# The hand-written order of a hybrid decoder step on one core, rewritten from the sixth projection item on

## The chip, the core and the metric

One core of one Trainium2 chip runs the whole kernel. The metric is the device time of one execution in microseconds (us). TensorE (PE), VectorE (DVE), ScalarE (ACT), GpSimd (POOL) and SyncE (SP) each run their own queue of instructions; they meet through semaphores only.

## What is computed

One decoder layer over 256 prompt rows and 8 decoding rows (264 columns in all, model width 1024), with three token mixers side by side, in float32. Cut to its core:

```python
h = rms_norm(x, norm1_w) * (1 + sc1) + sh1          # sc, sh, g: six parts of silu(c) @ ada_w + ada_b
u_pool, q_a, k_a, v_a, q_d, k_d, v_d, z, b_raw, a_raw = split(h @ w_in)
y_pool = pool_mixer(u_pool, ...)                    # windows 2, 4, 8, 16
y_att = moba_attention(rms(q_a), k_all, v_all)      # prompt: causal, 8 heads; decoding: 8 x 1024 cached rows
y_dn = rms(gated_delta_rule(conv(q_d), conv(k_d), conv(v_d), g, beta, S0)) * silu(z)
x = x + g1 * (concat(y_pool, y_att, y_dn) @ w_out)
h2 = rms_norm(x, norm2_w) * (1 + sc2) + sh2
x = x + g2 * ((silu(h2 @ w_gate) * (h2 @ w_up)) @ w_down)
```

A decoding row keeps the three best of its four cached blocks of 256 keys. The outputs also hold the new keys and values, the pooling and convolution tails and the delta states.

## The kernel before

**One order for three engines.** The middle of the kernel, from the first projection to the first output products, is a list of steps written out by hand, `ORDER` (lines 86 to 90). TensorE (lines 842 to 844), VectorE (1439 to 1441) and ScalarE (1744 to 1746) each walk through this list and run their own part of a step, if they have one. So the list fixes the sequence on each engine; what stands between two steps on one engine need not stand between them on another. GpSimd has a sequence of its own (1884 to 1991), which the list does not touch.

**The ring.** The list also fixes the order of the loads (lines 92 to 102). `W n` loads and projects a block of two column groups of w_in (1 MB). `A n` loads two halves of ada_w (1 MB each) and forms four groups of the modulation. `K n` loads four cached key pages (1 MB in four transfers) and `V n` twice four value pages. SyncE issues the loads in this order into a ring of five slots; the load of a turn waits until the item five turns before it is used up (lines 259 and 2036). Seven items lie outside the ring, in tiles that are free by then, and are put in at fixed turns (lines 2008 to 2016): the first half of value 0 five turns behind the last projection item, into hT, once that item's products are done; others behind K13, K14 and K15. The page numbers of an item are read into registers right before its wait (lines 265 to 267).

**The steps.** The names in the list:

- `K` (VectorE, lines 1055 to 1072): a product of 128x2048 keys with the query's broadcast row, then a reduction. 16 items, two for each decoding row.
- `TI`, `L`, `M`, `N`: the inversion of the delta rule's triangular matrices in six levels. L: TensorE products, copied by ScalarE (P1). M: TensorE products, subtracted by VectorE. N: TensorE transposes, copied by ScalarE. GpSimd prepares each level's masked matrix (1898 to 1906).
- `S`, `T`, `O` (head 0 to 7 of the prompt's attention): scores, masked by VectorE and exponentiated by ScalarE; normalised by VectorE, transposed by TensorE, copied by ScalarE; output product, of which VectorE takes every second. The copy of T2 waits for O0 (line 1584).
- `A`, `B`: modulation products, copied by ScalarE; B transposes the copy, VectorE reduces it.
- `KROW`, `VROW`, `KR`, `VR`, `TAILS`: transposes of new keys, values and tails for output.
- `UA`, `UB`, `UC`, `UD`: values, states and outputs of the delta rule; `XB`, `XC`: its decoding step; `XD`: its norm.
- `OQ`, `OWN`, `DMAX`, `DEXP`: choice of blocks and weights of the cached pages. `V` (lines 778 to 790, 1370 to 1379): page values times weights on TensorE, masked by VectorE; `F`, `VE`, `VT`: their sums and turn.
- `MX`, `MW`, `MD`: the mixed rows and the output weights split into two parts each; `PA`: the four output blocks that are begun early, over the four chunks that are not attention.
- `Z n` (lines 357 to 367): n products of the identity that nobody reads, on TensorE.

```python
            def idle(n):
                b = min((b for b in range(8) if b not in open_banks), key=lambda b: opened_at[b])
                keep_awake(b, n)
```

A filler waits for its bank to be free like any product. DNORM (10) and XC (9) contain fillers too. Behind the list TensorE finishes the output blocks and streams w_gate, w_up and w_down in three-product form.

Of the kernel before, what the change touches and what calls it, by code (L numbers as in the profile page):

```python
# [35 lines left out]
def build(nc, x_prompt, x_sample, cache_k, cache_v, state_pool, state_conv, state_delta, page_table,  # L36
# [21 lines left out]
    GC = GH * DV // P  # L58
# [24 lines left out]

    ORDER = ("W1 W2 QS W7 K0 CEXT W8 K1 QSUM W9 K2 QNORM W10 BA CONV AB W3 DSUM K3 Z6 W4 DNORM KSUM K4 GN W5 K5 GC "
# [3 lines left out]
             "XD MX MW0 V5 V6 MW1 PA0 V7 VE PA1 PA2 VT PA3 MD").split()  # L90
    ORDER = [(st.rstrip("0123456789"), int("0" + st.lstrip("ABCDEFGHIJKLMNOPQRSTUVWXYZ"))) for st in ORDER]
    for st, n in ORDER:
        if st == "W":
# [7 lines left out]

    win_order = [n for st, n in ORDER if st == "W"]

# [5 lines left out]
    MIXED_FIRST = [c for c in range(DC) if not PCH <= c < PCH + AC]  # L109
    LATE = [n for n in range(2 * DC // 4, 6 * DC // 4) if ("A", n) not in ORDER]  # L110
    for i in range(DFF // IW):
# [12 lines left out]
    with ctx:  # L124
# [26 lines left out]
        S2 = sb("S2", [P, GC, DV])  # L151
# [70 lines left out]
        S1 = tmp("S1", [P, GC, DV])  # L222
# [64 lines left out]

        EARLY = sum(st == "MW" for st, n in ORDER)
        part_free = {}
# [44 lines left out]
        def _(pe):  # L334
# [506 lines left out]
            }  # L841
            for st, n in ORDER:
                if st in go:
# [1256 lines left out]
```

How the kernel before makes its waits and increments, by code:

```python
        def load_pages(eng, item, part):  # L261
            kind, (q, hf) = item
            first = q * NPG + hf * PGI
            pages = [eng.value_load(table[0:1, first + k:first + k + 1], min_val=0, max_val=NPHYS - 1) for k in part]
            if item in before:
                eng.wait_ge(*released[before[item]])
            s = place[item][0]
            for k, page in zip(part, pages):
                eng.dma_start(place_of[s][:, k * AW:(k + 1) * AW],
                              (cache_k if kind == "k" else cache_v)[0, bass.ds(page, 1)].rearrange("o t h d -> (o t) (h d)"))\
                   .then_inc(slot_full[s], 16)
# [8 lines left out]
        def arrived(eng, item):  # L281
            eng.wait_ge(slot_full[place[item][0]], full_count(item))
            return place_of[place[item][0]]
# [17 lines left out]
        def full(eng, name):  # L302
            b, n = filled[name]
            eng.wait_ge(bank_full[b], n)
            return bank[b]
# [13 lines left out]
            def chain(ins):  # L320
                n[0] += 1
                ins.then_inc(s, 1)
                eng.wait_ge(s, n[0])
# [13 lines left out]
            def opened(name, b, readers=1):  # L337
                if frees[b]:
                    pe.wait_ge(bank_free[b], frees[b])
                open_banks.add(b)
                opened_at[b] = len(filled)
                fills[b] += 1
                frees[b] += readers
                assert name not in filled, name
                filled[name] = (b, fills[b])
                freed_by[name] = frees[b]
                return bank[b]
```

## Time and profile before

| | |
|---|---|
| median of 3 runs | 554.95 us (554.78 to 556.34) |
| the profiled execution | 554.2 us, of it the span from first to last instruction 552.4 |
| mean granted TensorE clock | 0.943 |
| busy: TensorE, VectorE, ScalarE, GpSimd | 501.7, 330.2, 171.6, 85.6 us |
| TensorE busy in the last 15 of 40 slices | 9 tenths or more of each |
| HBM | 113.04 MB read, 2.99 MB written |

In the timelines a row is: start, length in us, engine, line, operation, what it writes and reads, how many instructions were merged; in brackets the idle time before it and what ended it. A float32 product shows as two instructions. SPq is SyncE's queue, where the loads are issued. Lines 355, 946 and 1571 are helpers, so the tiles tell which step a row is: `hT,ring` a projection, `ring,cT` a modulation product, `mats` the inversion, `prod` and `s_all` the key items, `smpT` the attention, `ident` alone a filler.

### The profile page before, as it was taken

How to read it: one execution, taken by the hardware profiler on the slowest of the kernel's cores; microseconds unless marked ns; L12 is line 12 of the kernel's file. 1: busy time of each engine (PE TensorE's matmuls, PEld its weight loads, DVE VectorE, ACT ScalarE, POOL GpSimd, SP SyncE). 2: the span in 40 equal slices, each digit the busy share in tenths (PEclk: the TensorE clock that was granted, in tenths of full speed). 3: DMA queues.
4: the chain of work that ended last, by engine and by line, in shares of the span. 5: the costliest groups of instructions: out<-in, count | busy, mean ns of one | idle time of the engine just before them, and what ended most of it. 6: DMA issues, size and time to landing. Idle time of an engine off the chain costs nothing.

```text
span 552.4 us, 9724 instructions
## 1 busy us (share of the span) xinstructions
PE 501.7 (91%) x3667; PEld 416.6 (75%) x3667; DVE 330.2 (60%) x511; ACT 171.6 (31%) x252; POOL 85.6 (15%) x150
## 2 busy tenths in 40 slices
PE   6979999998899878697993699999999999999997
PEld 4557776776778756464941279799999999999996
DVE  2542388469768868877545447656656456644531
ACT  2301211722014523320204124564343343424330
POOL 6810000000123727735020000000000000000000
PEclk9999998999599979888997689999999999999999
DMA  9996495367127996977768897968465554555100
GB/s 295 336 313 239 135 283 173 137 166 249 44 75 244 323 362 202 366 263 244 232 213 293 276 297 237 297 192 262 154 199 182 181 201 134 173 171 188 63 10 30
DMA packets 98916, 116.49 MB, mean 211 GB/s; under 512 B 6301, under 2 KB 81262, under 8 KB 98854
## 3 DMA queue, kind: packets, MB, share of 16 engines
q1 hardware_dynamic: 96674, 110.71, 61.6%
q0 software_dynamic: 1744, 4.04, 2.5%
q10 hardware_dynamic: 452, 1.13, 0.6%
q8 instruction: 29, 0.48, 0.3%
q14 instruction: 17, 0.14, 0.1%
HBM read 113.04 MB, written 2.99 MB: 210 GB/s over the span
## 4 chain that ended last, share of the span: by engine, by line
PE 70%; DVE 15%; DMA 6%; ACT 3%; issue 3%; SPq 3%; ACTq 1%; DVEq 0%
PE bank L355 66%; DMA ring<-in_ada_w_dram 4%; DVE prod L946 3%; DVE s_all L1066 3%; SPq L270 1%; SPq L265 1%; DVE mats L946 1%; DVE cv L1149 1%; PE bank L411 1%; DMA ring<-in_cache_k_dram 1%; DMA ring<-in_cache_v_dram 1%; DVE smpT L946 1%; DVE cv L1151 0%; PE bank L913 0%; DVE smpT L1091 0%
## 5 line engine op out<-in xcount | busy, mean ns | idle before, releaser
L355 PE MATMUL bank<-a_hi,w_part 128*128 128x264 f32 x832 | 154.9, 287 | 1.0 <-DVE a_lo L1474 0.7
L355 PEld LDWEIGHTS bank<-a_hi,w_part 128*128 128x128 f32 x832 | 130.5, 190 | 4.8 <-issue 4.2
L946 DVE TENSOR_TENSOR w_part<-ring,w_part 128x2048 fp32r<-128x2048 f32 (+1 forms) x36 | 80.3, 2232 | 76.6 <-ACT w_part L1726 76.5
L355 PE MATMUL bank<-a_lo,w_part 128*128 128x264 f32 x416 | 118.8, 285 | 0.0
L1726 ACT ACTIVATE w_part<-ring 128x2048 fp32r<-128x2048 f32 (+1 forms) x36 | 67.2, 1869 | 70.9 <-PE bank L355 69.0
L355 PE MATMUL bank<-hT,ring 128*128 128x264 f32 x352 | 84.7, 400 | 0.2 <-ACT proj L1565 0.2
L355 PEld LDWEIGHTS bank<-a_lo,w_part 128*128 128x128 f32 x416 | 79.3, 191 | 0.1
L355 PEld LDWEIGHTS bank<-hT,ring 128*128 128x128 f32 x352 | 68.1, 196 | 14.6 <-issue 2.8
L355 PE MATMUL bank<-hid_hi,w_part 128*128 128x264 f32 x352 | 64.9, 285 | 0.0
L355 PEld LDWEIGHTS bank<-hid_hi,w_part 128*128 128x128 f32 x352 | 54.5, 188 | 0.1
L355 PE MATMUL bank<-hid_lo,w_part 128*128 128x264 f32 x176 | 49.7, 282 | 0.0
L946 DVE TENSOR_TENSOR prod<-ring,vql 128x2048 f32<-128x2048 f32 x16 | 37.7, 2357 | 8.3 <-DMA ring<-in_cache_k_dram 4.7
L1066 DVE TENSOR_REDUCE s_all<-prod 128x32 f32<-128x2048 f32 x16 | 36.6, 2286 | 0.6
L1565 ACT ACTIVATE proj<-bank 128x264 f32<-128x264 f32 x22 | 8.6, 389 | 83.1 <-PE bank L355 83.0
L355 PEld LDWEIGHTS bank<-hid_lo,w_part 128*128 128x128 f32 x176 | 33.1, 188 | 0.0
L355 PE MATMUL bank<-ring,cT 128*32 128x256 f32 x384 | 29.6, 455 | 3.9 <-DMA ring<-in_ada_w_dram 3.9
L355 PEld LDWEIGHTS bank<-mats 128*128 128x128 f32 x192 | 23.4, 199 | 3.5 <-issue 2.6
L355 PE MATMUL bank<-mats 128*128 128x128 f32 x192 | 25.0, 287 | 0.4 <-ACTq L1675 0.4
L355 PE MATMUL bank<-ring,prod 128*32 128x512 f32 x88 | 13.9, 736 | 12.5 <-DMA ring<-in_cache_v_dram 12.5
L355 PEld LDWEIGHTS bank<-ring,cT 128*32 128x32 f32 x384 | 12.6, 126 | 16.6 <-issue 7.5
L355 PE MATMUL bank<-ident 128*128 128x128 f32 x140 | 20.2, 299 | 2.2 <-POOLq L1807 1.9
L1905 POOL TENSOR_TENSOR mats<-mats,vql 128x512 f32<-128x512 f32 x12 | 15.8, 1336 | 35.8 <-PE bank L355 26.4
(357 smaller groups left out, 589.5 us busy)
## 6 DMA issues: line engine op xcount, KB each, us to landing
ring<-in_ada_w_dram SPq DMA_DIRECT2D x24, 1024.0 KB, 10.4
ring<-in_cache_k_dram SPq DMA_DIRECT2D x64, 256.0 KB, 3.6
ring<-in_w_in_dram SPq DMA_DIRECT2D x11, 1024.0 KB, 5.4
ring<-in_cache_v_dram SPq DMA_DIRECT2D x44, 256.0 KB, 3.2
ring<-in_w_gate_dram SPq DMA_DIRECT2D x11, 1024.0 KB, 5.2
ring<-in_w_up_dram SPq DMA_DIRECT2D x11, 1024.0 KB, 5.1
ring<-in_w_down_dram SPq DMA_DIRECT2D x8, 1024.0 KB, 5.2
ring<-in_w_down_dram SPq DMA_DIRECT2D x4, 768.0 KB, 4.9
```

Source lines behind the costliest of these rows:

```text
L265: pages = [eng.value_load(table[0:1, first + k:first + k + 1], min_val=0, max_val=NPHYS - 1) for k in part]
L270: eng.dma_start(place_of[s][:, k * AW:(k + 1) * AW], (cache_k if kind == "k" else cache_v)[0, bass.ds(page, 1)].rearrange("o t h d -> (o t ...
L355: return pe.matmul(out, lhsT, rhs, start=start, stop=stop, skip_group_check=True)
L411: pe.transpose(b[:, r * P:(r + 1) * P], x_nat[:, r, c * P:(c + 1) * P], ident[:, :])
L946: return v.tensor_tensor(out, a, b_, op)
L1066: ins = v.tensor_reduce(s_all[:, :].rearrange("p (n q h) -> p n q h", n=NPG, q=NS)[:, hf * PGI:(hf + 1) * PGI, q, :], prod[:, :].rearrange ...
L1149: v.scalar_tensor_tensor(out=cv[:, c, back:T], in0=proj[:, CV0 + c, 0:T - back], scalar=cw(i, c), in1=cv[:, c, back:T], op0=ALU.mult, op1= ...
L1565: freed(a.activation(proj[:, j, :], b[:, 0:NT], ACT.Copy), f"proj{j}")
L1726: inc(a.activation(w_hi[:, n % PARTS, 0:c], arrived(a, item)[:, 0:c], ACT.Copy), "w_high")
L1905: g.tensor_tensor(BT[:, n, :, :], MT[:, n, :, :], lvl[:, s, :].unsqueeze(1).to_broadcast([P, GH, P]), ALU.mult).then_inc(sem("BT"), 1)
```

## The change

Only the list is rewritten, from the steps behind K3 on:

```diff
-    ORDER = ("W1 W2 QS W7 K0 CEXT W8 K1 QSUM W9 K2 QNORM W10 BA CONV AB W3 DSUM K3 Z6 W4 DNORM KSUM K4 GN W5 K5 GC "
-             "GBC KNORM ROWS KK KR W6 K6 VR TI A4 W0 K7 KROW L1 K8 M1 VROW N1 L2 K9 M2 N2 K10 TAILS L3 S0 M3 N3 B4 T0 "
-             "K11 A5 L4 S1 M4 N4 B5 S2 L5 T1 O0 T2 A6 K12 S3 B6 M5 O1 S4 A7 T3 O2 K13 N5 S5 B7 T4 O3 A8 K14 L6 OQ M6 "
-             "S6 B8 UA T5 O4 A9 K15 B9 O5 POOL XB OWN S7 UB DMAX XC Z3 UC Z15 T6 T7 DEXP O6 O7 UD V0 V1 V2 V3 F0 V4 "
-             "XD MX MW0 V5 V6 MW1 PA0 V7 VE PA1 PA2 VT PA3 MD").split()
+    ORDER = ("W1 W2 QS W7 K0 CEXT W8 K1 QSUM W9 K2 QNORM W10 BA CONV AB W3 DSUM K3 W4 DNORM KSUM K4 GN W5 K5 GC GBC "
+             "KNORM ROWS KK KR K6 W6 Z3 VR K7 TI A4 KROW L1 K8 M1 W0 N1 K9 L2 VROW M2 N2 L3 TAILS K10 S0 M3 B4 Z3 N3 "
+             "T0 A5 K11 L4 S1 M4 B5 N4 S2 L5 T1 A6 T2 K12 S3 B6 M5 O0 O1 S4 O2 A7 T3 K13 N5 B7 Z3 S5 T4 O3 A8 OQ K14 "
+             "L6 B8 M6 S6 UA O4 T5 K15 A9 B9 Z3 O5 Z6 POOL UB XB OWN DMAX S7 XC UC Z6 T6 T7 DEXP O6 UD V0 O7 V1 V2 V3 "
+             "XD MX F0 V4 MW0 V5 V6 MW1 PA0 PA1 V7 VE VT PA2 PA3 MD").split()
```

By engine this is:

- SyncE's turns change from `W5 K5 W6 K6 A4 W0 K7 K8 K9 K10 K11 A5 A6 K12` to `W5 K5 K6 W6 K7 A4 K8 W0 K9 K10 A5 K11 A6 K12`, and at the end from `K14 A9 K15` to `K14 K15 A9`. The load of the delta states stays behind W6, the first value half stays five turns behind W0, so in front of K11.
- VectorE: the key items keep their places among the steps down to K13. B7 goes before S5, OQ before K14, B8 before M6, UB before XB, XD and MX before V4, the take of O7 behind V0.
- ScalarE: W0 behind L1, L3 before TAILS, A6 before T2, DMAX before S7.
- TensorE: W0 goes from in front of KROW to between M1 and N1, VROW behind L2, L3 before TAILS, B4 before N3, B5 before N4, A6 before T2, O0 behind M5, B7 before S5, B8 before M6, UB before XB, O7 behind V0, XD before F0, PA1 before V7, VT before PA2.
- Fillers: Z6 behind DSUM, Z3 before UC and Z15 behind UC (24 in all) become Z3 behind W6, Z3 behind B4, Z3 behind B7, Z3 behind B9, Z6 before POOL and Z6 behind UC (24).

## Rows read from the trace of the kernel before

**Rows 1.** Page, chain by engine; and the chain in order of time (start, us)

```profile
PE 70%; DVE 15%; DMA 6%; ACT 3%; issue 3%; SPq 3%; ACTq 1%; DVEq 0%
...
326.20 25.27 PE bank L355 x224
```

**Rows 2.** Page, costliest groups: count, busy us, mean ns, idle before

```profile
L946 DVE TENSOR_TENSOR prod<-ring,vql 128x2048 f32<-128x2048 f32 x16 | 37.7, 2357 | 8.3 <-DMA ring<-in_cache_k_dram 4.7
...
L1066 DVE TENSOR_REDUCE s_all<-prod 128x32 f32<-128x2048 f32 x16 | 36.6, 2286 | 0.6
```

**Rows 3.** Waits from 160 to 262 us: total us, times, longest

```profile
DVE smpT L946 <- PE bank L355: 6.1, 4, 5.1
DVE prod L946 <- DMA ring<-in_cache_k_dram: 4.7, 1, 4.7
DVE modT L983 <- PE bank L397: 4.4, 3, 1.9
...
DVE mixT L1096 <- PE bank L355: 2.8, 2, 2.5
```

**Rows 4.** Timeline of SyncE's queue, 100 to 350 us

```profile
160.36 15.81 SPq L270 DMA_DIRECT2D ring<-in_cache_k_dram  x16
179.38 2.03 SPq L270 DMA_DIRECT2D hT<-in_cache_v_dram  x4
...
186.09 9.49 SPq L2046 DMA_DIRECT2D ring<-in_ada_w_dram  x4
```

**Rows 5.** Timeline of TensorE, 108 to 352 us

```profile
109.19 7.36 PE L355 MATMUL bank<-hT,ring 128*128 128x264 f32 x32 [0.20 <-ACT proj L1565]
...
163.97 7.39 PE L355 MATMUL bank<-hT,ring 128*128 128x264 f32 x32
...
172.07 4.01 PE L355 MATMUL bank<-mats 128*128 128x128 f32 x32
...
176.80 0.66 PE L642 MATMUL bank<-ident,mats 128*128 128x128 f32 x4
...
198.53 1.93 PE L355 MATMUL bank<-ring,cT 128*32 128x256 f32 x16 [0.99 <-DMA ring<-in_ada_w_dram]
...
257.75 1.11 PE L355 MATMUL bank<-pdT,poolw 64*64 64x264 f32 x8 [1.07 <-DVE pdT L1133]
```

**Rows 6.** Value phase: timelines of SyncE's queue and of TensorE

```profile
296.63 14.77 SPq L270 DMA_DIRECT2D ring<-in_cache_v_dram  x16
...
315.46 1.94 PE L355 MATMUL bank<-ring,prod 128*32 128x512 f32 x8 [3.04 <-DMA ring<-in_cache_v_dram]
```

**Rows 7.** Timeline of VectorE, 108 to 262 us

```profile
161.34 0.68 DVE L1051 COPY nat<-bank 8x512 f32<-8x512 f32 x1
166.71 2.29 DVE L946 TENSOR_TENSOR prod<-ring,vql 128x2048 f32<-128x2048 f32 x1 [4.69 <-DMA ring<-in_cache_k_dram]
...
176.00 1.52 DVE L946 TENSOR_TENSOR mats<-mats,bank 128x512 f32<-128x512 f32 x2
...
182.39 1.52 DVE L946 TENSOR_TENSOR mats<-mats,bank 128x512 f32<-128x512 f32 x2
...
204.25 0.56 DVE L946 TENSOR_TENSOR smpT<-bank,cmask 128x384 f32<-128x384 f32 x1 [5.06 <-PE bank L355]
```

**Rows 8.** Windows: us, busy PE, PEld, DVE, ACT, POOL, PEclk, DMA, GB/s

```profile
136.00:140.00 4.00, 0.00 (x0) 0.00 (x0) 3.40 (x7) 1.11 (x5) 0.00 (x0) 0.67 0.83 267
...
144.00:148.00 4.00, 4.00 (x23) 3.85 (x22) 3.44 (x8) 0.00 (x0) 0.22 (x1) 0.50 0.23 68
...
212.00:216.00 4.00, 2.72 (x30) 1.74 (x34) 3.96 (x6) 2.67 (x8) 3.76 (x5) 1.00 0.05 15
```

**Rows 9.** Timelines in front of the page weights: TensorE and VectorE

```profile
270.44 3.62 PE L355 MATMUL bank<-ident 128*128 128x128 f32 x30
...
273.09 0.24 DVE L1359 TENSOR_SCALAR diags<-ident,blocks 64x64 f32<-64x64 f32 x1
...
274.64 2.00 PE L355 MATMUL bank<-diags,w_ab 64*128 64x64 f32 x16
```

## The prediction

> **What bounds the kernel now.** I read the chain of waits first. TensorE holds 70% of it, VectorE 15%, transfers 6% [rows 1]. The order is rewritten only between about 107 and 326 us, and from 326.20 on TensorE streams the output and feed-forward products at 25.27 / 224 = 0.113 us each [rows 1]. That part is the same in both kernels, so the question is how much earlier it begins. Before 326 three queues hand the lead to each other, and I read them one by one in the timelines.
>
> VectorE works through sixteen key items of 2.36 + 2.29 = 4.65 us [rows 2] with the delta and attention steps between them. In 160 to 262 us it waits 4.7 us for one key transfer, 6.1 for score products (5.1 of it once), 4.4 for modulation transposes and 2.8 for attention outputs [rows 3]. That is 18.0 us, and a new order can reach nothing larger there.
>
> SyncE issues every ring load in stream order. A load waits for the item five turns ahead of it to be used up. After the projection of item 6 it issues K7 to K10 in one piece, 15.81 us [rows 4]; then the first value half at 179.38, and only at 186.09 the modulation loads of A5. The second is read at 198.53, after a wait of TensorE for it [rows 4, 5].
>
> From 296.63 on SyncE issues four value items in 14.77 us: 1.9 us for the four issues of an item and 4.3 us from item to item, the rest being the reading of page numbers. TensorE waits 3.04 us for the last of them at 315.46 [rows 6]. So the value phase is a chain of page issues that starts when TensorE frees the slot of the second half of value 2.
>
> **The change, part by part** (times are those of the profiled execution, 552.4 us of span, 554.2 in all, 0.75 under the median of 554.95).
>
> *K6 and K7 ahead, W0 behind M1.* With the new turns K7's load follows the product of K4 and leaves near 127 us instead of 160.36. VectorE then begins K7 when the row copy ends, 161.34 + 0.68 = 162.05, not 166.71 [rows 7]: -4.65 us, the whole transfer wait. K8 follows K7 by 4.65; its slot (K6's) is free at 158.7, so it is landed at 166.7. The subtraction M1 comes at 171.35 for 176.00. But W0's 7.39 us of products [rows 5] move from before L1 to behind M1. L1 begins at 165.35 (before, 172.07) and L1 with M1 takes 4.0 us, so W0 runs 169.3 to 176.7 and N1 begins at 176.7, where it began at 176.80 [rows 5]. VectorE has finished K9 at 177.6 and finds M2 not before 181.9 (before, 182.39 [rows 7]). A new wait of 4.2 us takes the place of the one removed, and of the 4.65 us only 0.5 stays. W0's own load leaves at 160.8 and must be there at 169.3; each us later than that adds one.
>
> *A5 no longer behind the key items.* K7 and K8 are issued before W0, so SyncE issues K9 and K10 at 164.4 and 168.7 and A5's two loads at 170.7 and 171.1, not 186.09 [rows 4]. Behind them the first value half waits for W0's end (it lies in hT), 176.7; with 2.4 us of page reading and 2.0 of issue it delays K11 to 183.5, which is due at 193: covered, by about 4 us. The waits of TensorE for A5 go. B4 is moved ahead of N3, so its modulation transposes are ready when VectorE reaches them (1.24 us of the 4.4), so K11 starts at 193.0 and ends at 197.6. A5 runs 193.6 to 195.5 (before, 198.53 + 1.93 = 200.46 [rows 5]), then L4, then S1 at 198.3. The mask of S1 comes at 198.35 for 204.25 [rows 7]: -5.9 us. The 5.1 us wait [rows 3] is nearly gone.
>
> *The stretch from S1 to the pooling.* B5, B7 and B8 move before N4, S5 and M6: VectorE no longer waits for them. A6 moves before T2 on ScalarE, because T2's copy must now wait for O0, which moves behind M5: T2's copy comes at 212.5, and behind it on ScalarE stand S3's exponentials, which are due at 212.9, so nothing is late. The wait of 2.5 us (part of the 2.8) before the output copy of O3 shrinks, K14 starts behind it, and OQ's 0.9 us fills a wait for M6. In sum VectorE loses 4.7 + 5.1 + 4.4 + 2.5 = 16.7 us of waits and gains 4.2 (M2) and 0.6 (UA): -11.9 us when TensorE reaches the pooling products, at 257.75 now [rows 5]. The bounds are 0, if every wait comes back elsewhere, and -16.7.
>
> *The clock.* At 136 to 140 TensorE was idle and the granted clock fell from 1.00 to 0.67, then stood at 0.50 (1.2 GHz) for some 13 us although TensorE was busy [rows 8]. Yet at 212 to 216, busy 2.72 of 4 us, it stayed at 1.00 [rows 8]. My walk above has every product at 2.4 GHz; a gap of about 3.5 us stays in front of T4. I take 1.5 us for this, between 0 and the 6.5 us that 13 us at half rate cost: **-10.4 us** there.
>
> *Fillers.* 24 before and 24 after, at 3.62 / 15 = 0.24 us each [rows 9]. The fifteen in front of T6 ran from 270.44 to 274.06, and the weights of the page products, ready at 273.33, were read at 274.64 [rows 9]. With the three behind XC gone (0.7) and six in place of the fifteen, that step waits for VectorE only: **-2.0 us** (bounds 0 and -2.2). Six before the pooling products cover the wait of 1.07 us there [rows 5], at a cost of 0.35. UB before XB, the page exponentials before S7, O7 behind V0: each engine does the same work before value 2, nothing.
>
> *Value phase.* SyncE's own line in the new order (eleven page items from K14 at 216 on, 4.3 us apart, with the short loads) is ready for value 5 at 265, while TensorE frees its slot at about 273: the phase keeps its length of 29 us and shifts. XD and MX now stand before value 4 on VectorE, and value 4's masking waits for both. In my walk it ends 15 us after TensorE frees value 5's slot, and its bank is first wanted by value 6, whose transfer lands at 17: hidden, though narrowly; if it is late by 3 us it costs 1, and no load hangs on it. PA1 before V7 fills the 3.04 us wait for the last value half [rows 6]: 12 products at 0.113 us are 1.36 us, up to twice that at the low clock. They leave the path behind V7: **-1.4 us** (0 to -2.7).
>
> Sum: 10.4 + 2.0 + 1.4 = 13.8 us less, 554.2 - 13.8 = 540.4 for an execution like the profiled one, and with 0.75 for the median 541.2; I say 541.
>
> **The rivals.**
>
> *The engines' waits come back (0.23).* TensorE at 1.2 GHz through the attention and delta stretch, 206 to 235 us in my walk, where I count some 25 us of its work and only K13, K14 and the masks beside it to hide it; or W0 landing late between M1 and N1. For it: the clock was low in much of this stretch before, and the 1 MB loads of A5 were slow. Against it: TensorE is denser now and fewer loads crowd together. It gives back 5 to 10 us: 546 to 552.
>
> *Nothing comes out (0.07).* N1 does stay where it was; if what follows also keeps its place, because K11 behind the value half is late by the 5 us that the early A5 brings, only the fillers' share is left and lost again in the new wait of T2 for O0: 553.3 to 556.6.
>
> *Slower (0.06).* The six fillers behind DSUM are removed. They stood in the gap that ends when W4's products begin at 109.19 [rows 5]. If the clock falls there, TensorE, busy from 109.2 to 135.4, does this work at half rate. The whole stretch low costs 26 us less the 4.8 us that it idles behind: 21 us, against 13.8 gained, 562. It turns the sign from about 19 us of low work on; 13 us, as after 140, would only cost 6.5. Against it speaks that the gap is 1.8 us and the row at 212 shows such a one outlived.
> By the Trainium skill (TensorE: Matmul & The Clock Gate, part 1) the low clock is the default and activity releases it; this names the same danger and would also read the whole removal of cover as a loss. The drop behind 136 us agrees, the row at 212 us does not.
>
> *The forecast (0.64).* 536 to 546.
>
> **How the numbers follow.** Faster by over 0.3% (1.7 us, about what a measurement of this kernel can tell): the forecast and the first rival, 0.87. Same 0.07, slower 0.06. The far bounds of the three terms, 16.7 + 2.2 + 2.7 = 21.6 us, would give 533.4; the range reaches from 536, which leaves out only that all of it comes at once, to 552.5, the end of the first rival; outside lie the last two rivals and a small part of the low side, some 0.17.
>
> **What the profile of after would show.** VectorE's K7 at 162 without a transfer wait; N1 still near 177 and a new wait of about 4 us before M2; A5's loads near 171 and TensorE's A5 near 194; S1's mask near 198; pooling products near 247, page weights near 262; V7's second half still waiting for its transfer, near 302; the output products begun near 312. The forecast is wrong if K11 or W0 is waited for as a transfer, if the granted clock is 0.5 after 109, or if SyncE and not TensorE sets when value 5 is issued.

## The result, and the profile after

| | before | after |
|---|---|---|
| median | 555.64 us (4 runs, 554.78 to 556.92) | 549.64 us (4 runs, 548.25 to 550.52) |
| profiled execution, its span | 554.2, 552.4 | 550.52, 548.7 |
| mean granted clock | 0.943 | 0.947 |

The ratio of after to before is 0.987 [0.983, 0.990]: faster by about 7 us (6.0 between the medians of the table) where 13.8 were forecast. The same kernel measured again beside other runs gave 0.982 [0.978, 0.986], so the gain is 7 to 10 us. 549.6 lies in the predicted range and in the span of the first rival (546 to 552), not in that of the forecast (536 to 546).

**One correction before the traces are compared.** Here "before" and "after" stand for the two kernels, and the other names for the runs below. The code ahead of the change is the same in all of them, and VectorE's product of K6 comes 23.94 or 23.95 us behind K5's in every trace but one (w0_back_row, see there). Yet it begins at 156.16 us in the trace of before and at 157.4 to 161.2 in the sixteen others. The execution on which the prediction was worked out was an early one. So all stages below are counted from K6's product.

How far do stages counted so repeat? after and its repetition agree within 0.03 us at nearly all stages up to the pooling. But other kernels whose code is that of after up to a stage show more: tail_back, changed only behind value 3, stands 0.4 us later at S1's mask and 0.7 at S2, S5 and the pooling, and both_moves, changed only behind S1, 1.1 later at S1, because K11's keys came late there. So differences under about 0.7 us are not read as effects, unless many traces repeat them. w0_back, its repetition and both_moves were profiled in slow executions, over 1% longer than others of the same kernel; of them only what lies up to the pooling products is read.

| us behind K6 | before | after | difference | again | forecast |
|---|---|---|---|---|---|
| mask of S1 | 48.09 | 41.87 | -6.2 | -6.2 | -5.9 |
| mask of S2 | 53.12 | 47.83 | -5.3 | -5.3 | |
| mask of S5 | 74.55 | 70.67 | -3.9 | -3.9 | |
| pooling products | 101.59 | 94.43 | -7.2 | -7.1 | -10.4 |
| page weights read | 118.48 | 110.47 | -8.0 | -7.9 | -12.4 |
| value 5 issued | 130.40 | 123.42 | -7.0 | -6.9 | -12.4 |
| value 6 issued | 140.47 | 133.29 | -7.2 | -6.8 | -12.4 |
| first square sums of the second norm | 176.02 | 169.46 | -6.6 | -7.6 | -13.8 |

Value 5 is the prediction's name for the two halves issued at 286.56 us in before; the four of 296.63 in [rows 6] are those of values 6 and 7. In after value 5 is issued at 282.49, when TensorE frees the slot (SyncE waits 6.0 us for it), as forecast.

Page after, the chain by engine, against [rows 1]:

```profile
PE 71%; DVE 15%; SPq 3%; DMA 3%; ACT 3%; issue 3%; ACTq 1%; DVEq 0%
```

Waits from 160 to 262 us, against [rows 3]:

```profile
DVE mats L946 <- PE bank L355: 2.9, 1, 2.9
DVE smpT L946 <- PE bank L355: 2.6, 3, 1.1
DVE mixT L1096 <- PE bank L355: 2.3, 1, 2.3
```

The 4.7 us for K7's transfer are gone, those for the modulation transposes too, of the 6.1 for scores 2.6 are left. A new wait of 2.9 us stands before M2. Transfers went from 6% of the chain to 3%.

SyncE's queue, against [rows 4] and [rows 6]:

```profile
167.51 7.17 SPq L270 DMA_DIRECT2D ring<-in_cache_k_dram  x8
174.73 1.49 SPq L2046 DMA_DIRECT2D ring<-in_ada_w_dram  x2
...
186.10 1.91 SPq L270 DMA_DIRECT2D ring<-in_cache_k_dram  x4
...
292.36 14.88 SPq L270 DMA_DIRECT2D ring<-in_cache_v_dram  x16
```

K9 and K10 and, right behind them, A5's two loads, 14.3 us earlier behind K6 than in [rows 4]; then K11, 27.0 us behind K6 (forecast 27.3); VectorE doesn't wait for it in this trace. The last row is the same page-reading chain as before.

VectorE, against [rows 7]; and TensorE, against [rows 5, 6]:

```profile
165.05 2.29 DVE L946 TENSOR_TENSOR prod<-ring,vql 128x2048 f32<-128x2048 f32 x1 [0.21 <-DVE nat L1051]
...
184.22 1.52 DVE L946 TENSOR_TENSOR mats<-mats,bank 128x512 f32<-128x512 f32 x2 [2.89 <-PE bank L355]
...
200.94 0.56 DVE L946 TENSOR_TENSOR smpT<-bank,cmask 128x384 f32<-128x384 f32 x1 [0.95 <-PE bank L355]
...
202.18 1.54 DVE L1085 TENSOR_SCALAR st<-st 128x2 f32<-128x2 f32 x1
...
206.90 0.56 DVE L946 TENSOR_TENSOR smpT<-bank,cmask 128x384 f32<-128x384 f32 x1 [1.08 <-PE bank L355]
...
234.06 0.42 DVE L1096 COPY mixT<-bank 128x256 f32<-128x256 f32 x1 [2.27 <-PE bank L355]
```

```profile
171.74 7.29 PE L355 MATMUL bank<-hT,ring 128*128 128x264 f32 x32
178.86 1.04 PE L642 MATMUL bank<-ident,mats 128*128 128x128 f32 x8
...
211.35 3.30 PE L355 MATMUL bank<-ring,cT 128*32 128x256 f32 x32
...
231.94 0.61 PE L568 MATMUL bank<-ident,smpT 128*128 128x128 f32 x3 [4.37 <-DVE smpT L1091]
...
253.50 1.11 PE L355 MATMUL bank<-pdT,poolw 64*64 64x264 f32 x8 [0.50 <-DVE pdT L1133]
...
269.54 2.10 PE L355 MATMUL bank<-diags,w_ab 64*128 64x64 f32 x16
...
312.22 1.93 PE L355 MATMUL bank<-ring,prod 128*32 128x512 f32 x8 [3.72 <-DMA ring<-in_cache_v_dram]
```

K7 without a transfer wait, M2's wait, S1's mask 0.95 us after VectorE is free: as forecast. Then comes what was not: a VectorE operation on 128x2 elements that takes 1.54 us (line 1085, 0.17 elsewhere), a wait at S2, 2.27 us before O3's copy. TensorE stands still for 4.37 us before T4, and A6's products take 3.30 us where 1.93 is the length at full clock. GpSimd and ScalarE at the same places:

```profile
201.18 2.50 POOL L1905 TENSOR_TENSOR mats<-mats,vql 128x512 f32<-128x512 f32 x2
...
219.45 0.49 ACT L1591 ACTIVATE smpT<-bank 128x384 f32<-128x384 f32 x1 [4.15 <-PE bank L355]
```

GpSimd's level product ends at 203.68, VectorE's slow operation at 203.72. T2's copy on ScalarE waits 4.15 us for O0. Windows of after (columns as in [rows 8]):

```profile
212.00:216.00 4.00, 4.00 (x35) 1.93 (x27) 3.97 (x2) 0.92 (x2) 3.70 (x5) 0.60 0.42 116
232.00:236.00 4.00, 4.00 (x31) 2.00 (x35) 1.91 (x4) 0.66 (x3) 0.00 (x0) 0.57 0.70 228
264.00:268.00 4.00, 3.66 (x39) 3.41 (x38) 2.28 (x12) 1.20 (x7) 0.00 (x0) 0.80 0.84 249
```

The granted clock fell behind the gap before T1 (2.17 us), behind that before T4, and among the small products and fillers around UC. At UC it is not the order that decides. tail_back's rows are those of after within 0.05 us from 252 us on, until UC's six fillers (two instructions each):

```profile
265.85 2.48 PE L355 MATMUL bank<-ident 128*128 128x128 f32 x12
...
265.81 1.60 PE L355 MATMUL bank<-ident 128*128 128x128 f32 x12
```

The first is after's, at a clock of 0.59 (window 266 to 268), the second tail_back's, at 1.00.

### The profile page after: what moved, and what is told of

Its sections match the earlier page's. It is cut to its first block, busy times and chain, and to the rows that moved or that the text cites. A ratio compares the mean times of both kernels' runs of the same rounds, so it can differ in the third digit from the quotient of the medians.

```text
span 548.7 us, 9724 instructions
## 1 busy us (share of the span) xinstructions
PE 497.9 (91%) x3667; PEld 416.2 (76%) x3667; DVE 333.7 (61%) x511; ACT 171.5 (31%) x252; POOL 84.9 (15%) x150
## 4 chain that ended last, share of the span: by engine, by line
PE 71%; DVE 15%; SPq 3%; DMA 3%; ACT 3%; issue 3%; ACTq 1%; DVEq 0%
PE bank L355 66%; DVE prod L946 3%; DVE s_all L1066 3%; DMA ring<-in_ada_w_dram 2%; SPq L270 2%; SPq L265 2%; DVE mats L946 1%; DVE cv L1149 1%; DMA ring<-in_cache_v_dram 1%; DVE st L1085 1%; PE bank L411 1%; DVE smpT L946 1%; DVE cv L1151 0%; PE bank L913 0%; PE bank L568 0%
## 5 line engine op out<-in xcount | busy, mean ns | idle before, releaser
L946 DVE TENSOR_TENSOR prod<-ring,vql 128x2048 f32<-128x2048 f32 x16 | 39.2, 2451 | 3.8 <-ACTq L1609 2.9
L355 PE MATMUL bank<-ring,cT 128*32 128x256 f32 x384 | 28.2, 440 | 3.9 <-DMA ring<-in_ada_w_dram 3.9
L355 PE MATMUL bank<-ring,prod 128*32 128x512 f32 x88 | 14.2, 749 | 13.8 <-DMA ring<-in_cache_v_dram 13.8
L355 PE MATMUL bank<-ident 128*128 128x128 f32 x140 | 22.5, 317 | 2.2 <-POOLq L1807 1.9
L355 PEld LDWEIGHTS bank<-ring,cT 128*32 128x32 f32 x384 | 12.4, 123 | 15.1 <-issue 6.0
L355 PEld LDWEIGHTS bank<-ident 128*128 128x128 f32 x140 | 20.3, 223 | 3.3 <-POOLq L1807 1.9
```

Of the source, the lines that this page charges most:

```text
L355: return pe.matmul(out, lhsT, rhs, start=start, stop=stop, skip_group_check=True)
L946: return v.tensor_tensor(out, a, b_, op)
```

## The experiments

Every kernel is timed against the kernel before on its own chip; the stages are us behind K6.

| kernel | ratio to before, 95% | S1 | S2 | pooling | weights | value 6 |
|---|---|---|---|---|---|---|
| before | 1 | 48.09 | 53.12 | 101.59 | 118.48 | 140.47 |
| after | 0.987 [0.983, 0.990] | 41.87 | 47.83 | 94.43 | 110.47 | 133.29 |
| after_repeat | 0.982 [0.978, 0.986] | 41.88 | 47.84 | 94.45 | 110.63 | 133.63 |
| front_only | 0.992 [0.989, 0.995] | 42.38 | 51.30 | 99.71 | 116.60 | 138.90 |
| back_only | 0.995 [0.992, 0.998] | 48.15 | 52.74 | 98.52 | 114.70 | 138.06 |
| undo_t2 | 0.980 [0.976, 0.985] | 41.82 | 47.78 | 94.35 | 110.42 | 133.20 |
| fill_gaps | 0.987 [0.982, 0.993] | 42.14 | 48.10 | 96.04 | 111.68 | 133.93 |
| b_back | 0.990 [0.985, 0.995] | 42.35 | 50.50 | 94.90 | 110.05 | 132.81 |
| w0_back | 0.992 [0.989, 0.994] | 48.10 | 52.69 | 99.39 | | |
| w0_back_again | 0.989 [0.984, 0.995] | 48.17 | 52.76 | 99.40 | | |
| w0_back_row | 0.988 [0.983, 0.993] | 43.37 | 49.33 | 95.93 | 111.99 | 135.05 |
| w0_only | 0.997 [0.994, 0.999] | 45.14 | 53.11 | 100.24 | 117.13 | 139.09 |
| both_moves | 0.982 [0.978, 0.987] | 42.94 | 48.76 | 96.81 | | |
| tail_back | 0.990 [0.987, 0.994] | 42.30 | 48.51 | 95.16 | 110.31 | 133.24 |
| level_first | 0.985 [0.981, 0.990] | 41.79 | 46.38 | 93.31 | 113.56 | 136.85 |
| k14_fill | 0.982 [0.978, 0.986] | 42.11 | 48.22 | 93.22 | 108.37 | 131.09 |
| k14_fill_level | 0.980 [0.975, 0.985] | 41.73 | 46.32 | 90.51 | 105.66 | 128.76 |

An interval is 3 to 5 us wide, so a us or two is read from the stages, not from the times. In w0_back_row K6's product itself comes 0.94 us early; counted from K5's product like the others its stages are 42.4, 48.4, 95.0, 111.1 and 134.1.

**Front or back.** front_only is the new list up to K11 and the old one behind it, back_only the reverse.

```diff
 front_only: ... B4 Z3 N3 T0 A5 K11 | L4 S1 M4 N4 B5 S2 L5 T1 O0 T2 A6 K12 ...
 back_only:  ... N3 B4 T0 K11 A5    | L4 S1 M4 B5 N4 S2 L5 T1 A6 T2 K12 ...
```

> The new order up to K11, then the order of before (its fillers too, but for the six behind DSUM that the new front leaves out). Theory F (the gain is made by the early key loads and A5, and the new order behind K11 only moves waits about): about 6 us under the kernel before, 548.5 to 550.5, within 1 us of the kernel after; in the trace the mask of S1 stands near 201 as after and the pooling products near 252 to 254. Theory B (the back part gives a real share of the gain, as the prediction's sum has it: 16.7 - 5.1 - 4.7 = some 7 us of waits go there, 2 at the fillers): the waits for modulation transposes and before O3's copy return, 3 us or more slower than the kernel after, 552 to 554.

> The order of before up to A5, then the new order. Theory F: within 1.5 us of the kernel before (553.5 to 556); S1's mask stands near 204 as before and the pooling products within 1.5 us of 257.75. Theory B: 3 us or more under the kernel before, 550 to 552, with the pooling products near 254 and the weights of the page products near 271.

Theory B comes nearer: front_only's median of 552.61 us lies in its 552 to 554, and back_only gains 2.9 us where it wanted 3 or more. But the two parts do not add up. The new front brings 5.7 us at S1 and has 1.8 left at S2 and 1.9 at the pooling. The new back, without the new front, brings 3.1 at the pooling. Together they bring 7.2, more than the sum. The times fit in sign (some 4.5 and 3 us; 7 to 10 together). What eats the front's gain within one step of front_only is seen in VectorE's, GpSimd's and TensorE's timelines and the window behind them:

```profile
196.54 2.29 DVE L946 TENSOR_TENSOR prod<-ring,vql 128x2048 f32<-128x2048 f32 x1 [1.45 <-DMA ring<-in_cache_k_dram]
...
202.34 2.48 POOL L1905 TENSOR_TENSOR mats<-mats,vql 128x512 f32<-128x512 f32 x2
...
202.43 2.44 DVE L1085 TENSOR_SCALAR st<-st 128x2 f32<-128x2 f32 x1
...
205.57 1.97 PE L642 MATMUL bank<-ident,mats 128*128 128x128 f32 x8 [3.13 <-DVEq L1118]
...
204.00:208.00 4.00, 2.43 (x12) 2.31 (x12) 2.14 (x3) 2.01 (x6) 0.83 (x1) 0.55 1.08 362
```

The second and third rows end 0.05 us apart: VectorE's tiny operation is held until GpSimd's level product is done. M4, behind it, is late; N4 waits 3.13 us for M4; the clock goes to 0.55; B5, S2 and L5 run at the low rate. In before S1's mask came 5.7 us later and its statistics fell behind the end of that product (204.98), so the removed wait was also cover. Some 0.9 us of it belongs to this execution: the first row shows K11 waiting 1.45 us for its keys, with the code that after has up to there, and GpSimd's row broadcast and level hang on K11's score. From S1's mask to S2's it takes 8.9 us here, 8.0 and 8.2 in w0_only and b_back, which have the same steps there and no such wait, 6.0 in after and 5.0 in before. In back_only S1's mask still waits 5.48 us for A5, and L1085 takes 0.17:

```profile
207.80 0.56 DVE L946 TENSOR_TENSOR smpT<-bank,cmask 128x384 f32<-128x384 f32 x1 [5.48 <-PE bank L355]
...
209.04 0.17 DVE L1085 TENSOR_SCALAR st<-st 128x2 f32<-128x2 f32 x1
```

**The kernel after once more.** No edit.

> The kernel after, unchanged, as a second measurement and a second trace beside the kernels of this call. If the trace counted from the products before W4 is the same from run to run, S1's mask stands 92.5 us behind them and the pooling products 145.1, each within 0.1; the median lies within 2 us of 549.6. If the low clock and VectorE's slowed small operations come by chance, the pooling products move by 1 us or more.

It reproduces all stages up to the pooling within 0.03 us but one (S6's mask, 0.25): the low clock and the slowed operations are no chance there. They stand in tail_back too, a few tenths later. The pooled time is lower than in the first measurement.

**The moves of B.**

```diff
-M4 B5 N4 ... N5 B7 Z3 S5 ... L6 B8 M6 S6
+M4 N4 B5 ... N5 Z3 S5 B7 ... L6 M6 S6 B8
```

> The kernel after with the modulation transposes B5, B7 and B8 back where they stood: B5 behind N4, B7 behind S5, B8 behind S6. If the moves of B are what keeps the front's gain (in the run with the new front and the old back, VectorE waited 2.14 us for B5 and TensorE idled 3.13 before N4, whereupon its clock fell), the pooling products come 2 to 4 us later than in the kernel after, 147 to 149 behind the products before W4, and the time rises by as much (551.5 to 553.5). If the position of the output blocks, A6, T2, OQ and the other moves do it, it stays within 1 us.

VectorE waits 2.12 us for B5 and 1.15 for S2, and S2's mask comes 2.7 us later, as front_only's did:

```profile
207.53 0.31 DVE L983 TENSOR_REDUCE modT<-bank 128x36 f32<-128x144 f32 x1 [2.12 <-PE bank L397]
...
209.21 0.56 DVE L946 TENSOR_TENSOR smpT<-bank,cmask 128x384 f32<-128x384 f32 x1 [1.15 <-PE bank L355]
```

At the pooling 0.5 us of it are left, as much as this trace was late at S1 already, where its code is that of after. The expectation of 2 to 4 us falls: a wait removed here is mostly a wait made elsewhere, in both directions.

**The swap of A6, T2 and O0.**

```diff
-T1 A6 T2 K12 S3 B6 M5 O0 O1 S4
+T1 O0 T2 A6 K12 S3 B6 M5 O1 S4
```

> The kernel after, with O0 back before T2 and A6 behind T2, as before the change. If ScalarE's copy of T2 waiting 4.15 us behind O0 is what holds S3's exponentials (1.6 us late) and S4 behind them, S3's exponentials begin right when its mask is done and the time falls by 1 to 2 us against the kernel after (548 or less for 549.6). If that wait hangs on the row of VectorE anyway (O0 only comes earlier and takes its place), it stays within 0.5 us. If TensorE misses A6's products as cover of its wait, it is slower by up to 1.5 us and the clock lower at 212 to 220.

ScalarE's wait of 4.15 us for O0 before T2's copy, of which the prediction said "nothing is late", does hold S3's exponentials 1.6 us. Taking it away changes no stage of the table by more than 0.12 us, though: the masks of S3 and S4 are themselves 0.4 and 0.3 later, and by S5 both orders are level. The time lies within the interval of after_repeat. Neutral.

**Fillers against the low clock.**

```diff
-S2 L5 T1 A6 ... S5 T4 ... XC UC Z6
+S2 L5 Z8 T1 A6 ... S5 Z16 T4 ... XC Z3 UC Z3
```

> The kernel after, with eight filler products before T1 (1.9 us at full clock, idle gap 2.2 us), sixteen before T4 (3.9 us, idle gap 4.4 us), and three before and three behind UC in place of the six behind UC. If the low granted clock after these gaps (0.60 at 212 to 216, 0.57 at 232 to 236) gives the missing gain back, the clock stays at 1.00 there, A6 takes about 2 us for 3.30, A8 about 2 for 2.75, and the time falls by 2 to 4 us, 546 to 548. If TensorE's slow products lie beside VectorE's work anyway, the clock rises and the time stays within 1 us of the kernel after. If fillers run past the end of the gap, it is slower by up to 1 us.

The clock stays at 1.00 behind both gaps (windows at 213 and 233), but the pooling comes 1.6 us later than in after. S5's mask is 0.6 earlier, S6's the same. The sixteen fillers run 0.7 us past the gap, and the clock now falls in other places, to 0.77 at 221 and to 0.50 here:

```profile
245.00:249.00 4.00, 4.00 (x25) 2.60 (x28) 3.53 (x5) 0.90 (x4) 3.76 (x4) 0.50 1.05 385
```

With three fillers in front of UC and three behind it, T6 waits for VectorE's normalised rows:

```profile
270.04 1.17 PE L568 MATMUL bank<-ident,smpT 128*128 128x128 f32 x6 [0.69 <-DVE smpT L1091]
```

From the pooling to the page weights it takes 15.64 us so, and 15.15 in the four traces with all six behind UC and the full clock there: VectorE is what is waited for, but the three in front of UC hold it up by 0.5.

**The place of W0.**

```diff
 w0_back:     -TI A4 KROW L1 K8 M1 W0 N1       +TI A4 W0 KROW L1 K8 M1 N1        (in after)
 w0_only:     -TI A4 W0 K7 KROW L1 K8 M1 VROW  +TI A4 K7 KROW L1 K8 M1 W0 VROW   (in before)
```

> The kernel after with projection item 0 back before KROW, L1, K8 and M1; the key loads and A5 stay early. By the prediction's walk it is neutral or worse by up to 1 us: W0's 7.3 us stand before L1 and M1, M1's wait of about 5 us comes back and M2's of 2.9 goes. If W0 behind M1 carries the front's gain, S1's mask comes 3 us or more later than 92.5 and the time rises by 2 to 4 us.

> The kernel of w0_back once more, for a second trace and a second time. If the late query rows (a wait of 1.74 us) and K10's product of 5.68 us beside GpSimd come from the position of W0, they stand again, S1's mask 10 us or more later than the 92.5 of the kernel after, counted from the products before W4, and the time is 3 to 6 us over the kernel after (551.5 to 555). If they were a chance of that one execution, S1's mask comes within 1.5 us of 92.5 and the time within 1.5 us of the kernel after.

> The kernel before with W0 alone moved behind M1. If W0's place carries the front's gain by itself, S1's mask comes 4 us or more before the 98.7 of the kernel before and the time falls by 3 to 5 us. If it only works together with K6 and K7 ahead (VectorE still waits some 4.7 us for K7's transfer, and A5 still stands behind the key items), S1's mask stays within 2 us of 98.7 and the time within 2 us of the kernel before.

W0 is far from neutral. With it back in front of L1 the whole gain at S1 is gone (48.10 and 48.17), although K6, K7 and A5 are loaded early, and the time is 1 to 5 us worse than after. Moved alone, in before, it brings 2.9 us at S1, between the two readings of the expectation, nothing at S2 and 1.4 at the pooling. Both edits move W0's load with the step. In w0_only K7 and K8 are therefore issued ahead of it and the 4.7 us for K7's transfer are gone, against what was expected, so its 2.9 us are not W0's products alone; in w0_back K8 waits 0.27 and 0.91 us for its keys. What it does is seen in the repetition, in GpSimd's and VectorE's timelines:

```profile
181.69 0.54 POOL L1882 DMA_DIRECT2D vql<-q_rows_dram  x1
...
190.25 5.31 DVE L946 TENSOR_TENSOR prod<-ring,vql 128x2048 f32<-128x2048 f32 x1 [2.10 <-DMA vql<-q_rows_dram]
```

GpSimd's program has the levels 1 and 2, two stores and then the broadcast of the query row that K10 needs. The second level waits for L1's products; with W0 in front of them the broadcast leaves at 181.69 (20.6 us behind K6; in after 174.80, 15.7 behind). K10 starts 8.6 us behind it, 2.10 after VectorE is ready. Then its product takes 5.31 us: it ends 2.2 us, about its own length, after GpSimd's fourth level, which begins at 190.89 and is over at 193.39. K10 began 0.6 us ahead of that level, and why it is held even so is not shown. To see whether this is the cause, the broadcast alone was moved in w0_back:

```diff
+            spread_query(5)
             level(1)
             level(2)
...
-            spread_query(5)
             level(3)
```

> The kernel w0_back (W0 in front of KROW, L1, K8 and M1, all else as after) with GpSimd's broadcast of query row 5, which K10 needs, in front of the first level instead of behind two levels' products and two stores. In w0_back K10 waited 1.7 to 2.1 us for that row and its product lasted 5.3 to 5.7 us. By theory G W0's place matters because it holds up GpSimd's queue: with the row early K10 starts within 0.3 us of its turn and its product takes 2.3 to 3 us, so S1's mask comes 4 to 5 us before the 48.1 of w0_back and the time falls by 3 to 5 us, near the kernel after. If W0's place matters through TensorE alone, S1's mask stays within 1 us of 48.1.

```profile
170.35 0.54 POOL L1882 DMA_DIRECT2D vql<-q_rows_dram  x1 [23.11 <-DVE s_all L1066]
...
186.63 2.29 DVE L946 TENSOR_TENSOR prod<-ring,vql 128x2048 f32<-128x2048 f32 x1 [0.22 <-DVE mats L946]
```

K10 takes 2.29 us and does not wait. S1's mask comes 4.7 of the 6.2 us earlier again behind K6, and 5.7 counted from K5, with W0 where it was; at the pooling 3.5 of 5.0, or 4.4. The two counts differ because the broadcast waits for a score (23.11 us) and holds GpSimd's first level back (157.90 in w0_back, 170.96 here), out of VectorE's way ahead of K6. So the edit moves that level too, and the share of the row alone is not separated. The time is the one part of the expectation that is not shown: 0.988 [0.983, 0.993] can't be told from w0_back's.

**GpSimd's level at S1.** In the kernel after, the fifth level goes in front of the broadcast of row 7:

```diff
-            spread_query(7)
             level(5)
+            spread_query(7)
```

> The kernel after with GpSimd's fifth level in front of the broadcast of query row 7 instead of behind it. The broadcast waits for K11's score (200.00), so the level begins at 201.18 and ends at 203.68, and VectorE's small operation of S1 (line 1085, 0.17 us elsewhere) lasts from 202.18 to 203.72. By theory G (GpSimd holds VectorE there) the level now begins with L4's product near 199.9 and ends near 202.4: line 1085 ends with it, 0.2 to 0.5 us long, S2's mask comes 1.0 to 1.3 us earlier than the 47.83 us behind K6, and 0.5 to 1 us of it reaches the pooling products (94.43). If the operation is slow for a reason of its own, it stays at 1.5 and nothing moves.

```profile
199.01 2.49 POOL L1905 TENSOR_TENSOR mats<-mats,vql 128x512 f32<-128x512 f32 x2 [6.78 <-PE bank L355]
...
201.92 0.17 DVE L1085 TENSOR_SCALAR st<-st 128x2 f32<-128x2 f32 x1
...
205.27 0.56 DVE L946 TENSOR_TENSOR smpT<-bank,cmask 128x384 f32<-128x384 f32 x1 [1.08 <-PE bank L355]
```

The level begins at 199.01 (199.9 was expected) and is over before the operation, which takes 0.17 us; S2's mask comes 1.45 us earlier, the pooling 1.1. Theory G holds. The Trainium skill (SBUF — State Buffer, "Who interferes with whom") states that VectorE, in its 2-port modes, and GpSimd take one pair of ports for the whole length of an instruction and that the other blocks fully. The two ends 0.03 to 0.05 us apart, in all eleven traces where the operation is slow at S1, agree with that; whether line 1085 runs in such a mode no row shows.

The page weights come 3 us later than in after, by the clock, in a stretch where TensorE is busy all the time:

```profile
262.00:266.00 4.00, 4.00 (x32) 3.54 (x33) 0.13 (x1) 1.89 (x9) 0.00 (x0) 0.50 0.76 231
...
261.69 1.65 PE L355 MATMUL bank<-ident 128*128 128x128 f32 x6
```

**Two more waits, and a cover for the gap before T4.** First S2 before N4 and A8, OQ and K14 before O3; then K14's part alone with a cover for the gap; then that with level_first.

```diff
 both_moves: -M4 B5 N4 S2 L5 ... S5 T4 O3 A8 OQ K14   +M4 B5 S2 N4 L5 ... S5 T4 A8 OQ K14 O3
 k14_fill:   -S5 T4 O3 A8 OQ K14                      +S5 Z13 T4 A8 OQ K14 O3
```

> The kernel after with S2 before N4 (VectorE waited 1.08 us for S2's scores behind N4, which itself waited for M4's VectorE half) and with A8, OQ and K14 before O3 (VectorE waited 2.27 us for O3's products with the key item behind it). If VectorE's line is the path from S1 to the pooling, as theory V has it, the sum comes out: pooling products 3 us earlier, 142 behind the products before W4, time 546 to 547.5. If the waits go to the next TensorE product, as 4.8 of the 11.9 us of the prediction did, 1 us or less: 548.5 to 549.6.

> The kernel after with A8, OQ and K14 before O3, as in both_moves, and thirteen fillers (3.1 us) in the gap of 4.4 us before T4. In both_moves K14's wait of 2.27 us came back as 0.8 before O3, 2.0 before B8 and 0.4 before M6, with TensorE at the low clock behind a gap of 3.8. If the clock is what brings it back, it stays at 1.00 here, the three waits fall to 1 us together and the pooling products come 1 to 2 us earlier than 145.1; time 547 to 548.5. If TensorE's line of products from T4 to S6 (8.2 us at full clock) is as long as VectorE's anyway, the pooling products stay within 0.6 us of 145.1 and the time within 1 us.

> The kernel k14_fill (K14 and A8 before O3, thirteen fillers before T4) with GpSimd's fifth level in front of the broadcast as well. If both gains add, the pooling products come 0.5 to 1 us before the 93.22 of k14_fill and the time is 544 to 545.5, under the kernel before by 1.9 to 2.2%. If VectorE's earlier line only waits at T1 or T4, it stays within 0.5 us of k14_fill.

both_moves gains nothing by its time. In its trace K11 waits 1.83 us for its keys, so it is late from S1 on; S2's exponentials now stand before N4's copies on ScalarE, so L5 waits 3.00 us; and K14 runs without a wait, but with A8 at the low clock the next steps wait instead:

```profile
210.66 3.75 PE L355 MATMUL bank<-mats 128*128 128x128 f32 x16 [3.00 <-ACTq L1675]
...
233.65 3.64 PE L355 MATMUL bank<-ring,cT 128*32 128x256 f32 x32
...
238.87 0.42 DVE L1096 COPY mixT<-bank 128x256 f32<-128x256 f32 x1 [0.82 <-PE bank L355]
241.32 0.31 DVE L983 TENSOR_REDUCE modT<-bank 128x36 f32<-128x144 f32 x1 [2.03 <-PE bank L397]
```

In k14_fill the thirteen fillers hold the clock and those waits go:

```profile
232.00:236.00 4.00, 4.00 (x45) 3.04 (x36) 3.93 (x3) 1.29 (x3) 0.00 (x0) 1.00 0.72 199
...
235.95 0.42 DVE L1096 COPY mixT<-bank 128x256 f32<-128x256 f32 x1
236.34 0.31 DVE L983 TENSOR_REDUCE modT<-bank 128x36 f32<-128x144 f32 x1
```

Counted from S5's mask, which lies ahead of the edit, the pooling comes 22.2 us behind it, 23.8 in after and 25.0 in both_moves, which has K14's move without the cover. Counted from K6 it comes 1.2 us before after's. With the level moved as well it comes 3.9 us before, at 90.51, and the page weights 4.8 (0.9 of that is the clock at UC, 1.00 here): more than the 1.1 and 1.2 us that the two bring alone, and than the 0.5 to 1 us expected on top of k14_fill. The level's part is 2.3 us at S5's mask, K14's 1.9 from there to S6's; 0.3 are lost behind it. Its median is 543.43 us beside 556.20 of before, the lowest of all. By the intervals it can't be told from after's second measurement; by the stages it is ahead at each.

**The tail.**

```diff
-V3 XD MX F0 V4 MW0 V5 V6 MW1 PA0 PA1 V7 VE VT PA2 PA3
+V3 F0 V4 XD MX MW0 V5 V6 MW1 PA0 V7 VE PA1 PA2 VT PA3
```

> The kernel after with XD and MX back behind value 4, PA1 back behind VE and VT back behind PA2. The prediction had 1.4 us for PA1; the trace of the kernel after shows some 0.4. By the second the time stays within 1 us of the kernel after (548.6 to 549.6) and the first square sum of the second norm comes 0.3 to 0.6 us later behind the issue of value 5; by the first it is 1.4 us slower, 550 to 551.

From the issue of value 6 to the first square sums it takes 36.38 us; after took 36.17 and, again, 34.77. So the three moves together are worth between 0.2 and 1.6 us, and the two traces of one kernel differ by as much (TensorE's wait for the last value half was 3.72 and 1.63 us). Over the traces at hand the old tail takes 35.6 to 36.4 us (four) and the new one 31.6 to 36.2 (ten), 1.5 less in the mean; the size stays open.

## Why the prediction was half right

- *Sign and front, right.* K7's wait went, A5's loads came at 174.73 (15.7 us behind K6; forecast 14.5), S1's mask moved by 6.2 us (5.9). M2's new wait is 2.9 us, not 4.2. But the step "of the 4.65 us only 0.5 stays", which counted W0's new place as neutral, left out GpSimd's queue: from L1's products hang its second level, two stores and K10's query row. W0's place is needed for all of the 6.2 us (w0_back), and 4.7 to 5.7 of them come back when the row is broadcast early (w0_back_row). K11, "covered by about 4 us", was not safe either: with the same front it waited 1.45 us in front_only and 1.83 in both_moves.
- *The step that failed: "The stretch from S1 to the pooling".* The sum had 10.4 us there, 4.5 beyond the 5.9 at S1; the trace has 7.2, which is 0.9 beyond the 6.2. The walk subtracted VectorE's removed waits and kept every length as it was; it even counted the wait before S1's mask whole (5.1 us), where its own times leave 0.75 of it. Shown: S1's statistics now fall under GpSimd's level (1.4 us at S2, level_first). Of the wait before O3's copy, which was to shrink from 2.5 us, 2.27 are left. The low clock behind the gap explains 0.8 of them (from T4 to the copy it takes 2.12 us in after, 1.33 in fill_gaps at full clock); it goes only when K14 stands ahead of O3 and the gap is covered (1.2 us at the pooling, k14_fill). The two together are worth 3.9 us (k14_fill_level), more than the 3.2 missed. Also shown: single waits can be exchanged without effect (b_back, undo_t2).
- *The clock, 1.5 us.* It fell behind both gaps, so the term had the right sign. Whether it costs depends on who is late next: fillers alone brought nothing (fill_gaps), with K14 in the gap they did.
- *The fillers, 2.0 us: 1.7 at full clock, 0.7 to 0.9 in after's two traces.* From pooling to page weights it took 16.89 us in all three traces with the old order there (before, front_only, w0_only), and 15.15 in four with the new one (b_back, tail_back, k14_fill, k14_fill_level). It took 16.04 and 16.18 in after and its repetition, where the clock fell at UC's fillers. So the term was nearly right by itself; what it left out is that the clock may now fall here, and that the order does not decide whether it does.
- *"O7 behind V0: nothing".* It cost 0.9 us. From the page weights to the issue of value 5 it takes 11.92 us in the three traces with the old order and 12.85 to 13.03 in the eleven with the new one, tail_back among them, where XD and MX stand as before. What is left in this stretch is O7 (VectorE takes it between V0 and V1 now); it was not tried alone.
- *The tail, 1.4 us (PA1):* open between 0.2 and 1.6.
- *Together:* of the 13.8 us, after's trace has 6.6 at the first square sums. The 7.2 missing are 3.2 up to the pooling, 1.2 at the fillers, 0.8 up to value 6 and 2.0 in the tail, where it lost 0.6 instead of gaining 1.4; its repetition has 7.6.
- *The rivals.* The first, the engines' waits come back, gave the size: 546 to 552. Of its two places the low clock was one; W0 landing late was not (7.29 us, no wait). The Z6 rival did not happen: W4's products ran at full clock without the fillers (7.36 us).

## What to carry to other kernels

A removed wait may have been cover: when an engine comes early, look at what GpSimd runs at its new time, and follow GpSimd's own queue (its broadcasts and stores too) back to the product that releases it. Where two engines hand the lead to each other every few us, don't add up the waits of one; walk both, with the lengths that they have beside each other (here half of the sum came). Here fillers paid only where the work that became early was the next to be waited for. And when a list sets both the loads and the steps, moving a step moves its load: check both before an effect is put down to one.

## What was not expected of the hardware

- An operation on 128x2 elements took 1.54 us in after and 2.44 and 2.45 in front_only and both_moves on VectorE (0.17 alone) and each time ended within 0.05 us of GpSimd's product. A product of 128x2048 took 5.31 and 5.68 us in the two traces of w0_back (2.29 alone) and ended 2.2 us after GpSimd's level.
- The clock fell behind an idle gap of 2.17 us (after, 208.7 to 210.9) but in before a gap of 2.17 us too, the one that reaches into the window at 212 of [rows 8], left it at 1.00. And it fell to 0.50 in level_first at 262 with TensorE busy throughout with small products and fillers, which made the step from pooling to page weights 20.25 us for 16.04. With the same order in this step ten traces have three kinds of result, and the clock goes with them: 15.15 us (four, clock at 1.00), 16.04 to 16.18 (five, low from UC's fillers on) and this 20.25.
- With the same code ahead of the change K6 began between 156.2 and 161.2 us, while the stages from there to the pooling differed by 0.7 us or less between traces of the same code, and by 1.1 where K11's keys came late: one execution's absolute times are a poor base for a sum, its differences a better one.
